# Chunk stores on ScalarE's queue, a four-bank first maximum pass, and x transposes inside the sample loop

### What is the reference?

```python
proj = x @ w_in
qa, ka, va, fa, qb, kb, vb, rb, a1, ga, gb = jnp.split(proj, _split_points(), axis=-1)
# A: 8 heads of 64, causal, logits + (C[t] - C[s]); the samples also see 256 past keys
s = jnp.einsum('bqhd,bkhd->bhqk', q, k) * (DH_A ** -0.5)
s = s + jnp.transpose(cq, (0, 2, 1))[..., :, None] - jnp.transpose(ck, (0, 2, 1))[..., None, :]
p = jax.nn.softmax(jnp.where(mask, s, -jnp.inf), axis=-1)
oa = jnp.einsum('bhqk,bkhd->bqhd', p, v)
# B: gated linear attention from qb, kb, vb and the decay a1 @ w_a2; then
merged = sigmoid(ga) * (oa @ w_a_out) + sigmoid(gb) * (ob @ w_b_out)
x1 = LN(alpha * x + merged @ w_o)
# then a convolutional FFN and a gated per-layer embedding
```

### What was edited?

The chunk stores move from SyncE's program to ScalarE's, behind its own copy. The first head's row scores use four banks; six row scores of the second head, and the split of the second pair of heads' q and k, are placed around the first head's maximum transpose. Six of the nine second x transposes are put in the sample loop, and two thirds of the first `qb` product in its last steps. The past keys, x tiles and weight chunks 12 and 13 get other places and other times of loading, GpSimd's work on row sums is spread over the heads, and one wait ahead of the FFN is placed later.

```diff
@@ TensorE @@
-                if n >= 2:
-                    pe.wait_ge(s_mx, n - 1)
+                if n >= 4:
+                    pe.wait_ge(s_mx, n - (3 if n < NR else 1))
-                o, t = bank[:, n % 2, 0:b - a], slice(i * P, (i + 1) * P)
+                o, t = bank[:, row_bank(n), 0:b - a], slice(i * P, (i + 1) * P)
...
+        def row_bank(n):
+            return n % 4 if n < NR else n % 2
...
+            for u in range(3):
+                row_scores(1, u)
             turn_max(0)
+            for u in range(3, 6):
+                row_scores(1, u)
...
+            def turn_again(n):
+                pe.wait_ge(s_xt[n], 32)
+                turn_x("xT2", n, xs2[n])
...
+                if b < 6:
+                    turn_again(TURN_X2[b])
                 if b < DEC_B:
                     sample_scores(b)
                 if 1 <= b <= DEC_B:
                     sample_turn(b - 1)
+                if b in QB_EARLY:
+                    g = QB_EARLY[b]
+                    copied(pe, *[("xT2", n) for n in range(3 * g, 3 * g + 3)])
+                    thirds(("qb", 0), ("qb", 0), x_parts, only=(g,))
...
-            for n in range(NT):
-                pe.wait_ge(s_xt[n], 32)
-                turn_x("xT2", n, xs2[n])
+            for n in TURN_X2[6:]:
+                turn_again(n)
...
-            copied(pe, ("wo", 1, NT - 1), ("x1T", NT - 3))
+            copied(pe, ("wo", 1, NT - 1))
@@ ScalarE @@
                 copy(ost[0:DH + 1, :], bank[0:DH + 1, 6 + c, :]).then_inc(s_oe, 1)
+                act.wait_ge(s_oe, 2 * h + c + 1)
+                r, t = h % 2 * DH, slice(c * 512, (c + 1) * 512)
+                act.dma_start(oa_out[r:r + DH, h // 2, t], ost[0:DH, :]).then_inc(s_oas2, 16)
+                act.dma_start(rs_out[h:h + 1, t], ost[DH:DH + 1, :]).then_inc(s_oas2, 16)
...
             v_hi(0)
+            qk_hi(1)
             max_row(0)
...
-                    if t == 1:
-                        qk_hi(1)
...
+                if b < 6:
+                    x_hi("xT2", TURN_X2[b])
+                if b == DEC_B:
+                    split_hi(12, 13)
...
+            qb_third(0, 2)
             split_hi(14)
+            qb_third(0, 1)
+            copied(act, *[("spv", b) for b in range(DEC_B)])
+            x_hi("xT2", *TURN_X2[6:])
+            copied(act, *[("soT", b) for b in range(DEC_B)])
+            act.dma_start(oa_out[:, :, SEQ:T], oas).then_inc(s_oas2, 16)
             act.wait_ge(s_oao, 64)
             act.wait_ge(s_oas2, 32 * 2 * H_A + 16)
-            x_hi("xT2")
             copy(a1T, a1s).then_inc(s_a1, 1)
@@ SyncE @@
-                if g:
-                    store_chunk(g - 1, 1)
-                store_chunk(g, 0)
...
-            sp.dma_start(oa_out[:, :, SEQ:T], oas).then_inc(s_oas2, 16)
```

More of the change, by code:

```diff
@@ L145, in build @@
         off["e2"], off["ph2"] = off["kT"], off["qT"]
-        place(off["qq1"], ("sP", 768), ("sPT", 768), ("om", 1024), ("oas", 512))
+        off["om"], off["sP"], off["sPT"], off["oas"] = off["kT"], off["kT"] + 2 * T, off["kT"] + 3 * T, off["ost"]
         off["kpT"] = off["qhi"]
-        for i, name in enumerate(("qq2", "kk2", "qc2", "kc2")):
-            off[f"kp{i + 4}"] = off[name]
+        place(off["ring"], ("kp4", 1024), ("kp5", 1024))
+        place(off["ringh"], ("kp6", 1024), ("kp7", 1024))
         for i, name in enumerate(("qq0", "kk0", "qc0", "kc0")):
@@ L236, in build @@
         xs = at(off["xs"], X_BUFS, 1024)
-        xs2 = [at(off["va"] + 1024 * i, 1024) for i in range(4)] + [at(off["kT"] + T * i, 1024) for i in range(4)] \
-            + [at(off["qT"], 1024)]
+        TURN_X2 = [6, 7, 8, 3, 4, 5, 0, 1, 2]
+        X2_HOME = {6: 0, 7: 1, 8: 2, 3: 3, 4: 4, 5: 0, 0: 1, 1: 2, 2: 3}
+        x2_homes = [at(off["va"] + 1024 * i, 1024) for i in range(4)] + [at(off["qT"], 1024)]
+        xs2 = [x2_homes[X2_HOME[n]] for n in range(NT)]
         qT, kT, va = at(off["qT"], 4, T), at(off["kT"], 4, T), at(off["va"], NT, 512)
@@ L264, in build @@
         oab = at(off["qT"] + T, 1024)
-        rbb = [at(off["kT"] + T, 1024)] * 3 + [at(off["e0"], 1024)]
+        rbb = at(off["kT"] + T, 1024)
         mparts, mhl = at(off["mparts"], 2, NP), rounded("m_hi_lo", off["mhl"], NP, 2)
@@ L566, in build @@
         KR, KC = 66, 98
+        QB_EARLY = {DEC_B: 2, DEC_B + 1: 1}
+        def row_bank(n):
+            return n % 4 if n < NR else n % 2
         def slot_parts(s):
@@ L589, in split_chain, with thirds @@
                 return chain(out, pairs)
-            def thirds(key, chunk, x, kt=KT, lhs=None, first=None):
+            def thirds(key, chunk, x, kt=KT, lhs=None, first=None, only=range(3)):
                 w = weights(pe, chunk) if lhs is None else lhs
-                for g in range(3):
+                for g in only:
                     if first is not None and key[-1] == 0:
@@ L600, in thirds @@
                 if chunk is not None:
-                    w_last[chunk] = (*key, 2)
+                    w_last[chunk] = (*key, only[-1])
             def pair_tile(o, chunk, n):
@@ L685, in row_scores @@
                     set_in(pe, h)
-                    if h:
+                    if h >= 2:
                         pe.wait_ge(s_mrow, h)
-                if n >= 2:
-                    pe.wait_ge(s_mx, n - 1)
+                if n >= 4:
+                    pe.wait_ge(s_mx, n - (3 if n < NR else 1))
                 qq, kk, qc, kc = sets[h % 3]
-                o, t = bank[:, n % 2, 0:b - a], slice(i * P, (i + 1) * P)
+                o, t = bank[:, row_bank(n), 0:b - a], slice(i * P, (i + 1) * P)
                 diag = b == (i + 1) * P
@@ L701, in turn_max @@
                 for i in range(NP):
-                    m = tr(ps[0:2, 0, i * P:(i + 1) * P], mhl[:, i, :].bitcast(F32), ident)
+                    m = tr(ps[0:2, 0 if h else 3, i * P:(i + 1) * P], mhl[:, i, :].bitcast(F32), ident)
                 m.then_inc(s_mtr, 1)
@@ L746, in _ @@
                     if h + 1 < H_A:
-                        if s < 4:
+                        if s < 4 and t >= 2:
                             for u in range(3 * s, 3 * s + 3):
@@ L818, in _ @@
             for h in range(H_B):
-                thirds(("qb", h), ("qb", h), x_parts)
+                thirds(("qb", h), ("qb", h), x_parts, only=range(3) if h else (0,))
                 thirds(("kb", h), ("kb", h), x_parts)
@@ L972, in first_chunk @@
                 assert [turn[k] % 4 for k in (("wo", 1, NT - 1), ("x1T", 6), ("x1T", 7), ("x1T", 8))] == [0, 1, 2, 3]
+                copied(pe, ("x1T", NT - 3))
                 up(0, 0, 1, 0)
@@ L1054, in split_hi, with x_hi @@
                         copy(ringh[:, n % W_SLOTS, 0:kt], ring[:, n % W_SLOTS, 0:kt]).then_inc(s_rh, 1)
-            def x_hi(key):
-                for n in range(NT):
+            def x_hi(key, *tiles):
+                for n in tiles:
                     o = product(act, (key, n))
@@ L1061, in _ @@
             act.wait_ge(s_const, 16)
-            x_hi("xT")
+            x_hi("xT", *range(NT))
             o = product(act, "cacheT")
@@ L1104, in max_row @@
                 set_in(act, h)
-                copy(sets[h % 3][2][96:98, :], ps[0:2, 0, :]).then_inc(s_mrow, 1)
+                copy(sets[h % 3][2][96:98, :], ps[0:2, 0 if h else 3, :]).then_inc(s_mrow, 1)
             def chunk_out(h, c):
@@ L1126, in _ @@
                         qk_hi(0)
-                if q == 0:
-                    split_hi(12)
             copied(act, *[("va", 1, n) for n in range(NT)])
@@ L1158, in _ @@
                         chunk_out(g, int(r > 1))
-            split_hi(13)
             def past_turned(b):
@@ L1185, in _, with qb_third @@
                                    accum_out=rs[:, b % 2:b % 2 + 1]).then_inc(s_exs, 1)
-            copied(act, *[("soT", b) for b in range(DEC_B)], *[("spv", b) for b in range(DEC_B)])
+            def qb_third(h, g):
+                o = product(act, ("qb", h, g))
+                copy(qb[:, g * THIRD:(g + 1) * THIRD], o[:, 0:THIRD], DK ** -0.5).then_inc(drained(("qb", h, g)), 1)
+            qb_third(0, 2)
             split_hi(14)
+            qb_third(0, 1)
[3 more added lines that the diff above has]
+            act.dma_start(oa_out[:, :, SEQ:T], oas).then_inc(s_oas2, 16)
             act.wait_ge(s_oao, 64)
             act.wait_ge(s_oas2, 32 * 2 * H_A + 16)
-            x_hi("xT2")
             copy(a1T, a1s).then_inc(s_a1, 1)
@@ L1201, in _ @@
             for h in range(H_B):
-                for g in range(3):
-                    o = product(act, ("qb", h, g))
-                    copy(qb[:, g * THIRD:(g + 1) * THIRD], o[:, 0:THIRD], DK ** -0.5).then_inc(drained(("qb", h, g)), 1)
+                for g in (range(3) if h else (0,)):
+                    qb_third(h, g)
                 m = 12 + 6 * h
@@ L1411, in split_lo, with x_lo @@
                             .then_inc(s_rl, 1)
-            def x_lo(key, rounds):
-                for n in range(NT):
+            turned = [0]
```

(92 more changed lines are left out.)

### Where does the old version spend its time?

The page is one execution under the profiler, slowest core; times in us unless marked ns, Lnnn a source line. Parts: engine busy times, 40 slices in busy tenths (PEclk is TensorE's granted clock), DMA queues, the critical chain, the costliest instruction groups (busy, mean ns, idle before and its releaser), DMA issues.

```text
span 2478.6 us, 31985 instructions
## 1 busy us (share of the span) xinstructions
PE 2338.6 (94%) x13127; PEld 2148.3 (87%) x13127; DVE 1279.3 (52%) x1695; ACT 672.7 (27%) x1077; POOL 256.2 (10%) x441
## 2 busy tenths in 40 slices
PE   7999999898989898999999989999999999998797
PEld 6997776697989798999999879999999999997685
DVE  4124662354544545000443456766776766766685
ACT  3113663242424232211222133122122122221210
POOL 0001012001010101000022121000000000000421
PEclk8998999999999999999999999999999999999798
DMA  5125654111112120311313201111011111111210
GB/s 138 43 82 147 150 142 156 49 35 56 52 48 60 32 75 20 114 41 33 120 41 106 98 21 49 43 35 51 31 47 43 34 51 43 34 43 53 95 43 34
DMA packets 154399, 160.28 MB, mean 65 GB/s; under 512 B 13898, under 2 KB 126982, under 8 KB 153126
## 3 DMA queue, kind: packets, MB, share of 16 engines
q1 hardware_dynamic: 145878, 126.58, 17.4%
q0 software_dynamic: 8416, 32.20, 3.7%
HBM read 122.26 MB, written 23.84 MB: 59 GB/s over the span
## 4 chain that ended last, share of the span: by engine, by line
PE 88%; DVE 4%; issue 2%; ACT 2%; DMA 2%; SPq 1%; POOL 1%; DVEq 0%; ACTq 0%; POOLq 0%
PE ps L582 74%; PE ps L924 3%; PE ps L845 2%; PE ps L733 2%; PE ps L693 1%; DVE sb L1400 1%; DMA ring_raw<-in_w_in 1%; DVE sb L1488 1%; PE ps L715 1%; DMA row_sums<-sb 1%; PE ps L716 1%; PE ps L694 0%; PE ps L892 0%; DVE ring_lo L1410 0%; DVE sb L1833 0%
## 5 line engine op out<-in xcount | busy, mean ns | idle before, releaser
L582 PE MATMUL ps<-x_hi,up_hi 128*128 128x384 f32 x1056 | 354.6, 336 | 7.1 <-issue 7.1
L1044 ACT ACTIVATE sb<-ps 128x384 f32<-128x384 f32 (+6 forms) x312 | 128.7, 435 | 832.8 <-PE ps L582 769.1
L582 PE MATMUL ps<-x_hi,up_lo 128*128 128x384 f32 x1056 | 354.5, 336 | 0.0
L582 PE MATMUL ps<-x_lo,up_hi 128*128 128x384 f32 x1056 | 354.1, 335 | 0.0
L1833 DVE TENSOR_TENSOR sb<-sb,ps 128x512 f32<-128x512 f32 x396 | 270.9, 688 | 117.4 <-PE ps L582 117.0
L582 PE MATMUL ps<-x_hi,ring_hi 128*128 128x384 f32 x960 | 322.8, 336 | 3.4 <-DVE x_lo L1417 3.4
L582 PE MATMUL ps<-x_hi,ring_lo 128*128 128x384 f32 x960 | 321.4, 335 | 0.0
L582 PE MATMUL ps<-x_lo,ring_hi 128*128 128x384 f32 x960 | 321.4, 335 | 0.0
L1410 DVE TENSOR_TENSOR ring_lo<-ring_raw,ring_hi 128x1024 fp32r<-128x1024 f32 (+1 forms) x68 | 78.4, 1160 | 314.3 <-ACT ring_hi L1044 313.9
L582 PEld LDWEIGHTS ps<-x_hi,up_hi 128*128 128x128 f32 x1056 | 199.0, 188 | 9.7 <-issue 7.3
L582 PEld LDWEIGHTS ps<-x_lo,up_hi 128*128 128x128 f32 x1056 | 198.9, 188 | 2.5
(11 more groups left out here) (268 smaller groups left out, 4256.4 us busy)
## 6 DMA issues: line engine op xcount, KB each, us to landing
ring_raw<-in_w_in SPq DMA_DIRECT2D x52, 512.0 KB, 3.9
up_raw<-in_w_up SPq DMA_DIRECT2D x44, 512.0 KB, 4.0
sb<-in_x_prompt SPq DMA_DIRECT2D x24, 512.0 KB, 7.4
down_raw<-in_w_down SPq DMA_DIRECT2D x22, 512.0 KB, 4.6
branch_b<-sb POOLq DMA_DIRECT2D x4, 1152.0 KB, 7.9
ob_raw<-branch_b POOLq DMA_DIRECT2D x4, 1152.0 KB, 9.5
out<-sb POOLq DMA_DIRECT2D x9, 512.0 KB, 3.0
kk<-k_hi SPq DMA_DIRECT2D x16, 256.0 KB, 3.8
```

The source lines that it names most:

```text
L582: m = mm(out, l, r, start=(n == 0), stop=(n == len(pairs) - 1))
L1044: return act.activation(out, in_, ACT.Copy, scale=scale)
```

### How fast was the old version?

| what | value |
|---|---|
| time, median of 3 runs | 2480.12 us (2478.81 to 2480.16) |
| the profiled execution | 2480.29 us, span 2478.6 us |
| TensorE matmul busy | 2338.6 us (94%) |
| VectorE busy | 1279.3 us (52%) |
| ScalarE busy | 672.7 us (27%) |
| GpSimd busy | 256.2 us (10%) |
| TensorE's share of the chain that ended last | 88% |

### What was predicted before the run?

The prediction took TensorE, busy 94% of the span, to bound the kernel. Gains of 6 (opening), 6 (stores) and 3 us (transposes), less 3 us for store issues, made 12 us: 2468 us, range 2456 to 2482.

### What happened to the run time?

Faster: a run takes 1.0% less time than it did.

The changed kernel takes 2454.73 us (median; 2453.02 to 2455.72) against 2479.79 us: a ratio of 0.9899 with a 95% interval of 0.9882 to 0.9916, 25.1 us faster. The forecast was 2468 us, 2456 to 2482.

What follows compares the result with a forecast made beforehand.

Steps and rivals of the forecast that it cites:

- the side: Sign of the whole change: faster, with chance 0.74; same 0.15, slower 0.11.
- The opening, counted as 6 us: Opening maximum pass, 206.06 to 219.41 us: 2 us from four banks, 4 us from second-head work filling TensorE's wait.
- The chunk stores, counted as 6 us gained and 3 lost: Attention stores near 263 and 381 us: ScalarE's own queue returns about 3 us each; issuing them costs 3 us.
- both stores: Stores that ScalarE waits for until 263.16 and 381.60 us, claimed queued on SyncE amid large loads; 3 us back each.
- The 3 us of cost: Attention: ScalarE issues 32 stores at about 0.44 us, 14 us mostly in its waits for TensorE; charged 3 us.
- The x transposes, counted as 3 us: After the last sample, until 481.31 us: six of nine copies move into the loop, mostly paid again; 3 us gained.
- The strongest way to a loss: Store issues before the exponents delay TensorE nearly 14 us, loop transposes cost 6 us, cancelling gains: 2486 us; slower 0.11.

### Why the forecast had the side right and the size wrong

The main cause: of the 25.1 us, nearly all comes from two edits, and the forecast mis-sized one and left out the other. The opening (four banks for the first head's row scores, six row scores of the second head and the next q/k split brought forward) alone made the kernel before 10.3 us faster (2468.82 us), and shortened its attention by 14.4 us in the trace; the moved wait ahead of the FFN alone made it 12.5 us faster (2466.63 us), of which 9.2 us lie at the wait itself. With the chunk stores added to these two the kernel took 2455.02 us, and the whole change 2454.73 us.

- **The moved wait, which the forecast did not count: the step that failed most.** The forecast said that the change acts between 205 and 482 us, and gave the wait placed later no term. The kernel before waited 7.08 us at 1457 us for the low part of an x1 tile that the next products don't read, and TensorE came out of that wait at half clock: 0.52 us a product until 1469 us, 0.33 after. Moved behind the first two thirds of the FFN's first product, the same wait costs nothing. The FFN's first product comes 7.0 us earlier against the first product with `w_o`, and 2.1 us more are back by the first product with `w_down`: 9.1 us in all (9.2 with this edit alone). The 7.08 us stood in the profile before as idle time of the FFN's products.
- **The opening, counted as 6 us: the step that was mis-sized most.** The forecast gave 2 us to a shorter first maximum pass, and 4 us to row scores of the second head and the next q/k split in TensorE's wait for the first maximum row. The mechanism was right: TensorE runs ahead on four banks, and row scores of the second head fill that wait. The opening alone measured 14.4 us in the trace. In the whole change 11.5 us lie in the opening itself: the second head's maximum transpose came 34.0 us after the first row score before, and 22.5 us after. The forecast named no row for its 2 and 4 us, and did not ask at which clock TensorE runs there. With the banks alone the attention shrank by 3.3 us, with the early q/k split too by 7.1, with the six early row scores too by 14.4, and only with these did the granted clock stay at 1.00 from 215 to 235 us; the 3.3 us are hardly more than the 2.1 us by which the attention differed between two executions of the same attention code (181.2 and 183.3 us). The clock's own part is an estimate from these two executions: their mean granted clock from 210 to 240 us was 0.77 and 0.60, that is 14 and 24 us at half clock, and the second head's maximum transpose came 30.6 and 34.0 us after the first row score, so 10 us at half clock went with 3.4 us. The kernel with the banks and the split had 0.72 there, 17 us at half clock, or some 6 us of the 7.3 that the early row scores gave beyond these (14.4 less 7.1). No run held the clock without moving the row scores, so what the clock gives and what the filled wait gives are not shown apart.
- **The clock.** Before, it stood at 0.50 from 215 to 235 us, behind waits of 0.24 to 0.48 us between row scores from 209 us on, and at 0.59 in the 6 us behind the 7 us gap ahead of the FFN; with both places filled it was 1.00. The Trainium skill, page "TensorE: Matmul & The Clock Gate", section "What's actually happening", says that the clock is throttled by default and that activity releases it. The trace agrees at both places.
- **The chunk stores, counted as 6 us gained and 3 lost.** Alone they gave 3.4 us of trace and 2.5 us of time, so the sum's net of 3 was near; but beside the opening and the moved wait they gave 0.6 us of trace. The forecast took both stores to be held up in SyncE's queue, 3 us each. At the first place this was so: ScalarE's copy had ended at 251.88, SyncE issued the store at 255.41, and ScalarE waited 2.19 us for it at 263.16. Issued by ScalarE 0.5 us after the copy, the store held nothing there, and the stretch between the two maximum transposes around it fell from 25.3 to 22.8 us. With the opening alone, the stores still on SyncE, it took 22.0 us already, so little was left to gain there; why it did is not shown. At the last head the step failed: SyncE had issued the store 0.5 us after the copy already (373.93 and 374.44), and the wait was for its landing 7.1 us later, while the DMA queues moved 373 GB/s. Issued by ScalarE in the whole change it still took 5.6 us to land, beside 410 GB/s. ScalarE's wait shrank from 3.38 to 0.99 us, its issues took 1.06 us back, and TensorE's wait went from 4.02 to 2.74 us. The 3 us of cost were nothing in the steady heads: from one maximum transpose to the next a head took 19.63 and 19.60 us before, 19.63 and 19.61 after, although ScalarE issues for 0.45 us per store; it issues in its waits for TensorE. At the last head, where there is no such wait, the 1.06 us shows.
- **Another queue.** With the stores alone on ScalarE's queue, its copy at the last head still waited 1.12 us for a landing beside SyncE's loads. The Trainium skill, page "DMA: Bandwidth & Descriptors", section "Issuing engines are not separate DMA queues", says that transfers started by different engines share the same DMA engines. The trace agrees in so far as the store still took 5.7 us to land in that run, against 7.1 us from SyncE's queue.
- **The x transposes, counted as 3 us.** From the first past-key transpose to the first product with `w_a_out` the whole change took 800.7 us; six kernels without the moved transposes took 800.6 to 803.0, and the kernel before 802.4. So no gain is shown beyond their spread. The forecast's reason was right that the transposes are paid again: the stage from the first past-key transpose to the last sample's product grew from 76.4 to 88.7 us, with two thirds of the first product in it, and the wait after it still ends with the last store's landing.
- **The strongest way to a loss**, 14 us of store issues ahead of the exponents and 6 us of transposes, didn't come: the steady heads show no trace of the issues. By the forecast's own terms it ends at 2485 us (2480 + 14 + 6 - 15), not 2486.

### What carries over to other kernels?

Where TensorE's program has a wait, ask which of the next products needs it, and put it behind those that don't; such a wait costs its length and the slow products after it (7.08 us cost 9.2 here). A late store has two parts, from the copy to the issue and from the issue to the landing: another queue took away 3 of the 3.5 us of the first part at one place, and 1.5 of the 7.1 us of the second at another. Where an instruction waits for several things, look up in the program what it needs before you believe the one that a row names. Before row durations go into a sum, look at the granted clock of their stretch, and ask whether the change fills the waits ahead of it.

### What was not expected of the hardware?

- A gap of 7.08 us cost 9.2 us: behind it products of 384 columns took 0.52 us in place of 0.33 until 1469.0 us, five us after TensorE began again. At the FFN's start the wait itself gave 7.0 us of this, the products behind it the rest.
- The opening differs between executions of unchanged code: with an edit only in the FFN, the clock was back at full by 230 us in place of 237, and the attention took 181.2 us in place of 183.3.
- A store issued by ScalarE occupied its queue for 0.45 us, as one by SyncE did (0.44 to 0.49 us; medians).
